# Second layer's attention outputs stored as two split parts in their own heads, and another order at the start of the last head

## The chip, the cores and the metric

The kernel runs on one core of one Trainium2 chip. The metric is the device time of one execution in microseconds (us); the median of the runs shown is compared. The core has five engines that run their own queues and meet only through semaphores: TensorE (PE, with PEld for its weight loads), VectorE (DVE), ScalarE (ACT), GpSimd (POOL) and SyncE (SP, which here only issues DMAs).

## The reference

Two layers over x of 1024 tokens by 1024 features, with a residual sum after each, and a norm at the end. Layer 0 is a gated delta rule; the change does not touch it. Layer 1, which it does touch, is cut here to what matters:

```
u = rmsnorm(h, norm_w[1])
q, k, v, gate = split(u @ w_in, 4)          # 8 heads of 128
for each block of 128 queries, causal (key < query):
    z      = (q_blk @ k.T) * 128**-0.5
    log_1m = where(mask, log_sigmoid(-z), 0)
    tail   = reverse_cumsum(log_1m) - log_1m
    A      = where(mask, exp(log_sigmoid(z) + tail), 0)
    o_blk  = A @ v
h = h + (o * silu(gate)) @ w_out            # then out = rmsnorm(h, final_norm_w)
```

## The kernel before

Everything is float32. The large products are made in three matmuls each: both operands are split into an upper part rounded to fp32r and the rest (`x_hi`, `x_lo`), and hi·hi, lo·hi and hi·lo are summed in PSUM. So each tile that TensorE reads in a large product must exist as a pair of fp32r tiles: `u_hi` and `u_lo`, each 128 partitions by 8 blocks by 1024 tokens. `u_lo` shares its memory with `o_raw`, a plain float32 tile of the same shape.

Layer 1 works head by head, h = 0 to 7. `attend(h, follow)` exists once per engine (ACT L1420, DVE L1920, PE L2325) and has eight steps s = 0 to 7, one for each block of 128 queries, the widest (1024 keys) first, so step s works on 1024 − 128s keys. One step's chain runs through three engines:

- PE: `scores` (L2282) into PSUM
- DVE: `mask` of the diagonal block (L1881)
- ACT: `softplus`, three passes (L1412, L1416, L1418)
- DVE: `softplus_sum` (L1886), `scan` (L1893), `exponent` (L1900)
- ACT: `weights`, an exp (L1407)
- PE: `transpose_a` (L2295); DVE: `copy_aT` (L1908); PE: `weigh`, the product with v (L2308)

`scores(h, s+2)` reuses the PSUM banks of step s, so in PE's queue it waits for `exponent(h, s)`, and the step s+2 that it opens is in turn wanted two steps later. Each engine executes its own queue strictly in the order in which the code is written; that order is fixed by hand in `attend`.

In heads 0 to 6 (`follow` is true) PE fills the time between these pieces with the projections of the next head: two "pairs" of seven groups of 12 matmuls (L609, order p1, p6, p2, p7, p5, p4, p3). DVE adds their results (L1543), ACT and POOL split their weights (L535, L551), POOL also makes sums of the weights (L543 to L546). The last head (h = 7, `follow` is false) has no next head. There PE fills in the first two column blocks of the output product: `products(("out", 0), ...)` (L454) and `second_block` (L642), which read `u_hi` and `u_lo` block by block, block k being head k's output.

A head's result is gated by DVE: `gate_out(h, part_no)` (L1918) multiplies PSUM by `b_g` and writes half of the tokens (part 0 is the upper half, ready at step 4; part 1 the lower half, ready after step 7) to `o_row`. SP stores it to DRAM (`store_b`, L848). When the projections are all done and `u_lo` is free, SP reads the seven stored heads back to `o_raw` (L868), and in the last head ACT makes `u_hi` (`output_upper`, L1142) and DVE makes `u_lo` in place (`output_lower`, L1553), one block of 128 x 1024 in each step. Head 7 is written to `o_raw` directly and split at the end.

`bg_done` in the last head comes from ACT's Silu of the gate (L1440, between two table loads), which waits for POOL's `scale_gate` (L1064), which waits for DVE's last projection sum (the p3 take, L1543).

After the last head the "tail" runs: the other column blocks of the output product (L620), the final norm, and the stores.

## Time and profile before

| what | us |
|---|---|
| median of three runs | 1395.1 |
| lowest and highest run | 1394.11 and 1395.24 |
| the profiled execution | 1395.69 |
| its span, first to last instruction | 1394.0 |
| PE busy in that span | 1341.4 (96%) |
| DVE, ACT, POOL busy | 942.8, 666.6, 587.2 |
| mean granted TensorE clock | 0.992 |

The span begins and ends inside the execution: 1.7 us of it lie around the span. Head 6 of layer 1 lies at about 1196.2 to 1257.2 us of the span, the last head at 1257.2 to 1312 us, the tail behind that; heads 0 to 6 follow each other at a distance of about 61 us. A busy share says nothing on what is late; the waits, the order of time on each engine and the granted clock do. In the rows below "idle before" stands in square brackets with the instruction that ended it. An instruction's row may begin a little before the one ahead of it has ended.

### The profile page before, as it was taken

Reading aid. Unit: us, or ns where it says so; the run is one execution under the profiler, and the core shown is the slowest. Engines: PE = TensorE matmul, PEld = TensorE weight load, DVE = VectorE, ACT = ScalarE, POOL = GpSimd, SP = SyncE. Lnnn points to the kernel's source line nnn. Section 1 sums busy time; section 2 is a strip of 40 time slices with the busy share of each in tenths; the row PEclk is TensorE's granted clock in tenths of the full one; section 3 lists DMA queues with packets and bytes.
Section 4 is the critical chain, followed back from the end, with each engine's and each line's share of the span. In section 5 each row is a group of like instructions: output and inputs, shape, how many; then the busy total and the mean of one; then the engine's idle time right before and its main releaser. Section 6 shows DMA issues by size and latency. Waiting matters only on the chain.

```text
span 1394.0 us, 18930 instructions
## 1 busy us (share of the span) xinstructions
PE 1341.4 (96%) x7213; PEld 1079.8 (77%) x7213; DVE 942.8 (68%) x1651; ACT 666.6 (48%) x994; POOL 587.2 (42%) x384
## 2 busy tenths in 40 slices
PE   7999999999999999998998999999999999997997
PEld 5787888888888887886886678777787877775786
DVE  5587778868786868876336956776767677677413
ACT  6254435353535344355225655556555555655323
POOL 6433233332334333335214785636365463622241
PEclk9999999999999999999999999999999999999999
DMA  7210110101111011103213311112111111104433
GB/s 194 65 46 16 31 39 24 54 23 39 31 39 35 27 39 37 38 19 114 70 52 93 120 31 31 46 38 69 38 38 47 32 45 39 53 23 144 166 106 136
DMA packets 107899, 80.97 MB, mean 58 GB/s; under 512 B 2993, under 2 KB 98338, under 8 KB 107810
## 3 DMA queue, kind: packets, MB, share of 16 engines
q1 hardware_dynamic: 107810, 79.77, 19.0%
q8 instruction: 58, 0.95, 0.3%
q14 instruction: 31, 0.25, 0.1%
HBM read 62.98 MB, written 16.78 MB: 57 GB/s over the span
## 4 chain that ended last, share of the span: by engine, by line
PE 80%; DVE 11%; ACT 4%; issue 3%; DMA 1%; POOL 1%; DVEq 0%; SPq 0%; ACTq 0%
PE psum L454 26%; PE psum L609 17%; PE psum L620 5%; PE psum L2308 4%; PE psum L2282 4%; PE psum L2231 2%; PE psum L2295 2%; DVE stick L1893 2%; PE psum L2172 2%; PE psum L2219 2%; PE psum L2197 2%; PE psum L471 2%; DVE terms L1761 2%; PE psum L582 1%; PE psum L2181 1%
## 5 line engine op out<-in xcount | busy, mean ns | idle before, releaser
L454 PE MATMUL psum<-u_hi,w_hi 128*128 128x512 f32 x640 | 264.6, 413 | 6.7 <-POOL u_lo L986 3.0
L425 POOL TENSOR_TENSOR w_lo<-w_raw,w_hi 128x1024 fp32r<-128x1024 f32 (+1 forms) x57 | 137.2, 2407 | 315.1 <-ACT w_hi L420 315.1
L454 PE MATMUL psum<-u_hi,w_lo 128*128 128x512 f32 x640 | 259.8, 406 | 0.0
L454 PE MATMUL psum<-u_lo,w_hi 128*128 128x512 f32 x640 | 258.7, 404 | 0.0
L454 PEld LDWEIGHTS psum<-u_hi,w_hi 128*128 128x128 f32 x640 | 121.4, 190 | 35.1 <-issue 8.4
L454 PEld LDWEIGHTS psum<-u_hi,w_lo 128*128 128x128 f32 x640 | 121.2, 189 | 25.7 <-issue 1.9
L454 PEld LDWEIGHTS psum<-u_lo,w_hi 128*128 128x128 f32 x640 | 121.2, 189 | 23.9 <-issue 2.4
L420 ACT ACTIVATE w_hi<-w_raw 128x1024 fp32r<-128x1024 f32 (+1 forms) x57 | 58.6, 1028 | 167.5 <-PE psum L454 118.5
L1630 DVE SCALAR_TENSOR_TENSOR late<-raw,cols,late 128x1024 f32<-128x1024 f32 x72 | 118.7, 1648 | 1.9
L551 POOL TENSOR_TENSOR w_lo<-w_raw_b,w_hi 128x512 fp32r<-128x512 f32 x40 | 52.7, 1318 | 135.9 <-ACT w_hi L535 135.9
L1893 DVE TENSOR_TENSOR_SCAN stick<-soft 128x1024 f32<-128x1024 f32 (+3 forms) x64 | 103.8, 1622 | 0.2
L609 PE MATMUL psum<-u_hi,w_hi 128*128 128x512 f32 x240 | 97.9, 408 | 1.2 <-DVE b_raw L1543 1.2
L1245 ACT ACTIVATE v_new<-psum 128x128 f32<-128x128 f32 x64 | 17.7, 276 | 166.9 <-PE psum L2127 166.9
L1412 ACT ACTIVATE soft<-psum 128x1024 f32<-128x1024 f32 (+3 forms) x64 | 41.7, 651 | 111.9 <-DVE psum L1881 111.9
L609 PE MATMUL psum<-u_hi,w_lo 128*128 128x512 f32 x240 | 95.1, 396 | 0.0
L609 PE MATMUL psum<-u_lo,w_hi 128*128 128x512 f32 x240 | 94.8, 395 | 0.0
L980 POOL TENSOR_TENSOR Lb<-dec,level 128x256 f32<-128x256 f32 x48 | 61.0, 1290 | 76.6 <-PE psum L2219 50.7
L2282 PE MATMUL psum<-b_k,b_q 128*128 128x512 f32 (+1 forms) x192 | 75.3, 502 | 11.3 <-DVE stick L1900 10.7
L1543 DVE TENSOR_TENSOR b_raw<-b_raw,psum 128x512 f32<-128x512 f32 x75 | 51.2, 683 | 50.8 <-PE psum L609 50.8
L1651 DVE TENSOR_TENSOR raw<-psum,rsb 128x512 f32<-128x512 f32 x64 | 43.9, 687 | 59.1 <-PE psum L454 59.1
L551 POOL TENSOR_TENSOR w_lo<-w_raw,w_hi 128x512 fp32r<-128x512 f32 x39 | 56.3, 1445 | 55.0 <-ACT w_hi L535 54.4
L2308 PE MATMUL psum<-aT,b_v 128*128 128x128 f32 x576 | 75.6, 277 | 0.0
(290 smaller groups left out, 3203.8 us busy)
## 6 DMA issues: line engine op xcount, KB each, us to landing
w_raw<-in_a_w_in SPq DMA_DIRECT2D x33, 512.0 KB, 4.1
w_raw<-in_b_w_in SPq DMA_DIRECT2D x16, 512.0 KB, 4.8
w_raw_b<-in_b_w_in SPq DMA_DIRECT2D x16, 512.0 KB, 4.8
w_raw<-in_b_w_out SPq DMA_DIRECT2D x14, 512.0 KB, 4.2
x_stage<-in_x SPq DMA_DIRECT2D x8, 512.0 KB, 7.4
out<-fin_o SPq DMA_DIRECT2D x8, 512.0 KB, 2.6
b_rows<-o_row SPq DMA_DIRECT2D x14, 256.0 KB, 2.0
o_raw<-b_rows SPq DMA_DIRECT2D x7, 512.0 KB, 6.2
```

Source lines behind the costliest of these rows:

```text
L420: A.activation(tiles(w_hi, key), tiles(w_raw, key), ACT.Copy).then_inc(hi_done, 1)
L425: G.tensor_tensor(tiles(w_lo, key), tiles(w_raw, key), tiles(w_hi, key).bitcast(F32), ALU.subtract).then_inc(lo_done, 1)
L454: mm = PE.matmul(psum[:, half], (w_hi, w_hi, w_lo)[part][:, n % 2, k], (u_hi, u_lo, u_hi)[part][:, k, half * HALF:(half + 1) * HALF], star ...
L551: G.tensor_tensor(ring(w_lo, f), left(f), ring(w_hi, f).bitcast(F32), ALU.subtract).then_inc(s_lo, 1)
L609: mm = PE.matmul(pair_bank(p, name), ring((w_hi, w_hi, w_lo)[part], f)[:, j], right(*((u_hi, t_hi), (u_lo, t_lo), (u_hi, t_hi))[part], nam ...
L620: mm = PE.matmul(psum[:, (g - FIRST["out", 0]) % 2, 0:cols.stop - cols.start], (w_hi, w_hi, w_lo)[part][:, n % 2, k], (u_hi, u_lo, u_hi)[p ...
L980: G.tensor_tensor(packed(Lb[:, g, :, 0:SIDE], l), columns(half_of(dec, g), l, 0), mask.broadcast_to((P, 4, *mask.shape[2:])), ALU.mult).th ...
L1543: V.tensor_tensor(dst, so_far, pair_bank(p, name), ALU.add).then_inc(pair_dve, 1)
L1630: V.scalar_tensor_tensor(out=conv[:, s], in0=tap, scalar=by, in1=conv[:, s], op0=ALU.mult, op1=ALU.add).then_inc(convs.handle, 1)
L1893: V.tensor_tensor_scan(stick[:, slot, 0:w][:, ::-1], soft[:, slot, 0:w][:, ::-1], soft[:, slot, 0:w][:, ::-1], 0.0, ALU.add, ALU.bypass).t ...
L2282: mm = PE.matmul(psum[:, bk + c // HALF, 0:n], b_q[:, qb * P:(qb + 1) * P], b_k[:, c:c + n], start=True, stop=True)
L2308: mm = PE.matmul(psum[:, 7, t], b_v[:, blk, :], aT[:, s % 2, blk], start=blk == 0, stop=blk == qb)
```

## The change

The results of heads 0 to 6 are split in their own heads, not in the last. `o_part` (128 x 2 x 1024, fp32r) lies where `o_row` lay, and `o_row` now uses its first half alone: slot 0 holds the gated row and then, in place, its lower part; slot 1 holds the upper part. ACT's `output_upper(h, part_no)` and DVE's `output_lower(h, part_no)` work on halves of 512 tokens: part 0 of head h at its steps 5 (ACT) and 6 (DVE), part 1 in head h+1 at its steps 0 (ACT) and 1 (DVE). For head 6 part 1 that is the last head, step 0. `store_b` stores both parts, and waits for `output_lower` in place of `gate_out`. `load_b` reads them back to `u_lo` and `u_hi` themselves, two DMAs of 512 KB for each head: heads 0 to 3 after the group p5 of the last pair, heads 4 and 5 after all projections, head 6 after its own second store. In the last head PE waits for these DMAs (`o_back[k]`) where it waited for `u_lo_done`, and seven `output_upper` and seven `output_lower` of 128 x 1024 are gone.

Besides, the start of the last head has another order. DVE does `softplus_sum(7, 1)`, `scan(7, 1)`, `exponent(7, 1)` and `mask(7, 2)` before the p3 take and the two `scale_v`; ACT does `weights(7, 1)` right after the first weight split, before `softplus(7, 2)`. PE's and POOL's orders stay as they were.

The diff, cut to its core:

```diff
-    b_rows = nc.dram_tensor("b_rows", (H - 1, P, T), F32).ap()
+    b_rows = nc.dram_tensor("b_rows", (H - 1, P, 2, T), F32).ap()
...
-        o_row = sa("o_row", [P, 2, T])
+        row_mem = ExitStack()
+        o_row = sb("o_row", [P, 2, T], stack=row_mem)
+        row_mem.close()
+        o_part = sb("o_part", [P, 2, T], F32R, attn_mem)
...
+                if key == ("out", 0) and half == 0 and part == 0:
+                    if k < H - 1:
+                        PE.wait_ge(o_back[k], 48 if k < EARLY else 32)
+                    else:
+                        PE.wait_ge(u_lo_done, KB + 1)
...
             def store_b(h, part_no):
                 half = 1 - part_no
-                bo_done.wait(sp, h, part_no + 1)
-                sp.dma_start(b_rows[h][:, half_range(half)], o_row[:, h % 2, half_range(half)]).then_inc(o_out[h % 2], 16)
+                sp.wait_ge(bo_lo, 2 * h + part_no + 1)
+                sp.dma_start(b_rows[h][:, :, half_range(half)], o_part[:, :, half_range(half)].bitcast(F32)).then_inc(b_out[half], 16)
+
+            def load_b(k):
+                for half in range(2):
+                    sp.wait_ge(b_out[half], 16 * (k + 1))
+                for i, part in enumerate((u_lo, u_hi)):
+                    sp.dma_start(part[:, k, :].bitcast(F32), b_rows[k][:, i]).then_inc(o_back[k], 16)
...
+            sp.wait_ge(pair_ready, place(PAIRS - 1, "p5") + 1)
+            for k in range(HALF_KB):
+                load_b(k)
             sp.wait_ge(pair_ready, FACTORS)
-            for k in range(H - 1):
-                sp.wait_ge(o_out[k % 2], 16 * EARLY + 32 * (k // 2 + 1))
-                sp.dma_start(o_raw[:, k, :], b_rows[k]).then_inc(o_back[k], 16)
+            for k in range(HALF_KB, H - 2):
+                load_b(k)
+            store_b(H - 2, 1)
+            load_b(H - 2)
...
+            def output_upper(h, part_no):
+                t = half_range(1 - part_no)
+                bo_done.wait(act, h, part_no + 1)
+                A.activation(o_part[:, 1, t], o_row[:, 0, t], ACT.Copy).then_inc(bo_hi, 1)
...
                     if not follow and s == 0:
+                        output_upper(h - 1, 1)
                         split_hi(("out", 0))
+                        weights(h, 1)
...
+                    if s == 0 and follow and h > 0:
+                        output_upper(h - 1, 1)
+                    if s == 5 and follow:
+                        output_upper(h, 0)
...
+            def output_lower(h, part_no):
+                t = half_range(1 - part_no)
+                dve.wait_ge(bo_hi, 2 * h + part_no + 1)
+                V.tensor_tensor(o_part[:, 0, t], o_row[:, 0, t], o_part[:, 1, t].bitcast(F32), ALU.subtract
+                                ).then_inc(bo_lo, 1)
...
-                if 2 <= h < H - 1:
-                    dve.wait_ge(o_out[h % 2], 16 * EARLY + 32 * (h // 2))
+                if 1 <= h < H - 1:
+                    dve.wait_ge(b_out[half], 16 * h)
...
+                if not follow:
+                    softplus_sum(h, 1)
+                    scan(h, 1)
+                    exponent(h, 1)
+                    mask(h, 2)
                 ended_pair(14 * h + 10)
...
+                    if s == 1 and h > 0:
+                        output_lower(h - 1, 1)
                     if s == 4:
                         gate_out(h, 0)
+                    if s == 6:
+                        output_lower(h, 0)
```

How the queues move, at three places. First DVE at the start of the last head, from the last sum of head 6 on (L1543 is a projection sum, the second of them here the p3 take; L1873 `scale_v`; L1908 `copy_aT`; L1886, L1893, L1900 `softplus_sum`, `scan`, `exponent`; L1881 `mask`; L1553 `output_lower`). Before:

```order
L1543 TENSOR_TENSOR b_raw<-b_raw,psum 128x512 x2
L1881 TENSOR_TENSOR psum<-psum,causal 128x128
L1873 TENSOR_TENSOR b_v<-psum,rs_tok 128x512
L1908 COPY aT<-psum 128x512
L1873 TENSOR_TENSOR b_v<-psum,rs_tok 128x512
L1886 SCALAR_TENSOR_TENSOR soft<-psum,soft 128x896
L1893 SCALAR_TENSOR_TENSOR stick<-soft 128x896
L1908 COPY aT<-psum 128x512
L1900 TENSOR_TENSOR stick<-psum,stick 128x896
L1553 TENSOR_TENSOR u_lo<-o_raw,u_hi 128x1024
L1881 TENSOR_TENSOR psum<-psum,causal 128x128
```

Now the same stretch of DVE (L1571 sums, L1915, L1922, L1929 the three steps, L1910 `mask`, L1902 `scale_v`, L1937 `copy_aT`, L1582 the subtraction of `output_lower`):

```order
L1571 TENSOR_TENSOR b_raw<-b_raw,psum 128x512
L1915 SCALAR_TENSOR_TENSOR soft<-psum,soft 128x896
L1922 SCALAR_TENSOR_TENSOR stick<-soft 128x896
L1929 TENSOR_TENSOR stick<-psum,stick 128x896
L1910 TENSOR_TENSOR psum<-psum,causal 128x128
L1571 TENSOR_TENSOR b_raw<-b_raw,psum 128x512
L1902 TENSOR_TENSOR b_v<-psum,rs_tok 128x512
L1937 COPY aT<-psum 128x512
L1902 TENSOR_TENSOR b_v<-psum,rs_tok 128x512
L1937 COPY aT<-psum 128x512
L1582 TENSOR_TENSOR o_part<-o_row,o_part 128x512
L1910 TENSOR_TENSOR psum<-psum,causal 128x128
```

The three 896-wide steps went ahead of the p3 take, and a 128x512 subtraction stands where one of 128x1024 stood, before `mask(7, 3)`.

Second, ACT in the steps 0 and 1 of the last head, up to `weights(7, 2)` (L420 the second weight split, L1142 `output_upper`, L1407 `weights`, L1412 to L1418 `softplus(7, 3)`, L1440 and L1441 Silu with its two table loads). Before:

```order
L420 ACTIVATE w_hi<-w_raw 128x1024
L1142 ACTIVATE u_hi<-o_raw 128x1024
L1407 ACTIVATE stick<-stick 128x896
L1412 ACTIVATE soft<-psum 128x640
L1416 ACTIVATE soft<-soft 128x640
L1418 ACTIVATE soft<-soft 128x640
L1440 ACT_TABLE_LOAD
L1440 ACTIVATE b_g<-b_raw 128x1024
L1441 ACT_TABLE_LOAD
L1142 ACTIVATE u_hi<-o_raw 128x1024
L1407 ACTIVATE stick<-stick 128x768
```

Now the same stretch of ACT (L1430 `weights`, L1435 to L1441 `softplus`, first of step 2 and then of step 3, L426 the second weight split, L1466 and L1467 Silu):

```order
L1430 ACTIVATE stick<-stick 128x896
L1435 ACTIVATE soft<-psum 128x768
L1439 ACTIVATE soft<-soft 128x768
L1441 ACTIVATE soft<-soft 128x768
L426 ACTIVATE w_hi<-w_raw 128x1024
L1435 ACTIVATE soft<-psum 128x640
L1439 ACTIVATE soft<-soft 128x640
L1441 ACTIVATE soft<-soft 128x640
L1466 ACT_TABLE_LOAD
L1466 ACTIVATE b_g<-b_raw 128x1024
L1467 ACT_TABLE_LOAD
L1430 ACTIVATE stick<-stick 128x768
```

`weights(7, 1)` moved ahead of `softplus(7, 2)`, and the two copies to `u_hi` are gone from this stretch; the half copy that is new stands further ahead, before the first weight split.

Third, DVE at steps 6 and 7 of the heads 0 to 6, here head 6. Before:

```order
L1908 COPY aT<-psum 128x256
L1900 TENSOR_TENSOR stick<-psum,stick 128x128
L1886 SCALAR_TENSOR_TENSOR soft<-psum,soft 128x1024
L1881 TENSOR_TENSOR psum<-psum,causal 128x128
L1543 TENSOR_TENSOR b_raw<-b_raw,psum 128x512
```

Now the same stretch:

```order
L1937 COPY aT<-psum 128x256
L1929 TENSOR_TENSOR stick<-psum,stick 128x128
L1582 TENSOR_TENSOR o_part<-o_row,o_part 128x512
L1915 SCALAR_TENSOR_TENSOR soft<-psum,soft 128x1024
L1910 TENSOR_TENSOR psum<-psum,causal 128x128
L1571 TENSOR_TENSOR b_raw<-b_raw,psum 128x512
```

One subtraction of 128x512 was added ahead of the next head's `softplus_sum`.

## Rows read from the trace of the kernel before

**Rows 1.** Who waited for whom, last head: us in total, times, longest.

```profile
PE psum L2282 <- DVE stick L1900: 9.4, 4, 5.7
```

**Rows 2.** PE's waits in heads 0 to 6, 820 to 1255 us.

```profile
PE psum L2282 <- DVE stick L1900: 1.3, 7, 0.2
PE psum L609 <- DVE b_raw L1543: 1.2, 7, 0.2
```

**Rows 3.** Timeline of VectorE, start of the last head: start us, us, instruction.

```profile
1254.73 0.68 DVE L1543 TENSOR_TENSOR b_raw<-b_raw,psum 128x512 f32<-128x512 f32 x1
1257.42 0.69 DVE L1543 TENSOR_TENSOR b_raw<-b_raw,psum 128x512 f32<-128x512 f32 x1 [2.02 <-PE psum L609]
...
1259.69 0.68 DVE L1908 COPY aT<-psum 128x512 f32<-128x512 f32 x1
1260.52 0.69 DVE L1873 TENSOR_TENSOR b_v<-psum,rs_tok 128x512 f32<-128x512 f32 x1 [0.15 <-PE psum L2321]
1261.13 1.08 DVE L1886 SCALAR_TENSOR_TENSOR soft<-psum,soft 128x896 f32<-128x896 f32 x1
1262.24 2.86 DVE L1893 TENSOR_TENSOR_SCAN stick<-soft 128x896 f32<-128x896 f32 x1
...
1265.61 1.07 DVE L1900 TENSOR_TENSOR stick<-psum,stick 128x896 f32<-128x896 f32 x1
...
1269.28 0.30 DVE L1881 TENSOR_TENSOR psum<-psum,causal 128x128 f32<-128x128 f32 x1 [0.95 <-PE psum L2282]
...
1271.72 1.76 DVE L1893 TENSOR_TENSOR_SCAN stick<-soft 128x768 f32<-128x768 f32 x1
...
1274.91 0.95 DVE L1900 TENSOR_TENSOR stick<-psum,stick 128x768 f32<-128x768 f32 x1
```

**Rows 4.** Timeline of ScalarE, last `softplus` of head 6 to step 2.

```profile
1251.34 0.95 ACT L1418 ACTIVATE soft<-soft 128x896 f32<-128x896 f32 x1
...
1269.61 0.70 ACT L1412 ACTIVATE soft<-psum 128x640 f32<-128x640 f32 x1 [1.94 <-DVE psum L1881]
...
1275.54 1.06 ACT L1142 ACTIVATE u_hi<-o_raw 128x1024 fp32r<-128x1024 f32 x1
1276.50 0.83 ACT L1407 ACTIVATE stick<-stick 128x768 f32<-128x768 f32 x1
```

**Rows 5.** Timeline of TensorE, head 6 (first row) and last head.

```profile
1207.45 1.24 PE L2282 MATMUL psum<-b_k,b_q 128*128 128x512 f32 x4
...
1266.74 2.50 PE L2282 MATMUL psum<-b_k,b_q 128*128 128x512 f32 x4 [5.66 <-DVE stick L1900]
...
1277.38 0.66 PE L2295 MATMUL psum<-ident,stick 128*128 128x128 f32 x4 [0.34 <-ACT stick L1407]
```

**Rows 6.** Timeline of VectorE, head 5 step 7, head 6 steps 0 and 2.

```profile
1186.99 1.22 DVE L1886 SCALAR_TENSOR_TENSOR soft<-psum,soft 128x1024 f32<-128x1024 f32 x1 [2.41 <-ACT soft L1418]
...
1198.31 2.08 DVE L1893 TENSOR_TENSOR_SCAN stick<-soft 128x896 f32<-128x896 f32 x1
...
1217.15 0.69 DVE L1543 TENSOR_TENSOR b_raw<-b_raw,psum 128x512 f32<-128x512 f32 x1 [2.07 <-PE psum L609]
```

**Rows 7.** Timeline of GpSimd, head 5 step 6 (first row) and last head.

```profile
1186.44 1.29 POOL L546 TENSOR_TENSOR w_raw<-w_raw 128x512 f32<-128x512 f32 x1
...
1260.86 2.37 POOL L1064 TENSOR_TENSOR b_raw<-b_raw,rsb 128x1024 f32<-128x1024 f32 x1
1263.18 4.07 POOL L425 TENSOR_TENSOR w_lo<-w_raw,w_hi 128x1024 fp32r<-128x1024 f32 x1
```

**Rows 8.** Subtractions of 128x512 on VectorE by tile `t_lo`: ns min/median/max.

```profile
L1491 DVE TENSOR_TENSOR t_lo<-t_raw,t_hi x4: 684/1222/1782, 787.8 to 798.2; 128x512 fp32r<-128x512 f32 x4
```

**Rows 9.** Busy us (count) by stretch; clock, DMA share, GB/s last.

```profile
1257.15:1266.74 9.59, 3.58 (x21) 2.34 (x19) 8.46 (x10) 5.48 (x7) 8.19 (x3) 0.90 0.89 339
1266.74:1272.43 5.69, 5.69 (x24) 4.65 (x25) 4.16 (x5) 3.67 (x5) 0.51 (x1) 0.57 0.88 260
1272.43:1282.00 9.57, 6.92 (x40) 5.00 (x38) 7.57 (x10) 7.67 (x9) 0.00 (x0) 1.00 0.01 2
```

More of the change, by code:

```diff
@@ L272, in build @@
         o_out, o_back = [sem(f"o_out{i}") for i in range(2)], [sem(f"o_back{i}") for i in range(H - 1)]
+        b_out, bo_hi, bo_lo = [sem(f"b_out{i}") for i in range(2)], sem("bo_hi"), sem("bo_lo")
         oe_hi, oe_lo, ol_hi, ol_lo = sem("oe_hi"), sem("oe_lo"), sem("ol_hi"), sem("ol_lo")
@@ L449, in products @@
                     PE.wait_ge(pair_dve, 5 * (PAIRS - 1) - half)
-                if key in U_ROUND and half == 0 and part == 0:
-                    PE.wait_ge(u_lo_done, KB * U_ROUND[key] + k + 1)
+                if key == "gate" and half == 0 and part == 0:
+                    PE.wait_ge(u_lo_done, k + 1)
+                if key == ("out", 0) and half == 0 and part == 0:
[3 more added lines that the diff above has]
+                        PE.wait_ge(u_lo_done, KB + 1)
                 if key == ("early", 0) and half == 0 and part == 0:
@@ L1422, in attend @@
                 for s in range(NC):
-                    if s < NC - 1 or not follow:
+                    if follow and s < NC - 1 or not follow and s != 1:
                         weights(h, s)
@@ L1441, in attend @@
                         A.preload_act_table_set(LN_EXP)
-                    if not follow and s < H - 1:
-                        output_upper(s)
+                    if s == 0 and follow and h > 0:
+                        output_upper(h - 1, 1)
+                    if s == 5 and follow:
+                        output_upper(h, 0)
                 fill.to(2 * PAIR - GROUP)
@@ L1453, in _ @@
             bo_done.wait(act, H - 1, 2)
-            output_upper(H - 1)
+            A.activation(u_hi[:, H - 1, :], o_raw[:, H - 1, :], ACT.Copy).then_inc(u_hi_done, 1)
             arrive(act)
@@ L1548, in ended_pair @@
                     take_pair(p, name)
-            def output_lower(k):
-                dve.wait_ge(u_hi_done, KB + k + 1)
-                V.tensor_tensor(u_lo[:, k, :], o_raw[:, k, :], u_hi[:, k, :].bitcast(F32),
-                                ALU.subtract).then_inc(u_lo_done, 1)
+            def output_lower(h, part_no):
[3 more added lines that the diff above has]
+                                ).then_inc(bo_lo, 1)
             def rms_by_tokens(rnd):
@@ L1924, in attend @@
                     for s in range(NC):
-                        if s + 2 < NC:
+                        if 1 <= s < NC - 2:
                             mask(h, s + 2)
@@ L1993, in _ @@
             attend(H - 1, False)
-            output_lower(H - 1)
+            dve.wait_ge(u_hi_done, KB + 1)
+            V.tensor_tensor(u_lo[:, H - 1, :], o_raw[:, H - 1, :], u_hi[:, H - 1, :].bitcast(F32),
+                            ALU.subtract).then_inc(u_lo_done, 1)
             arrive(dve)
```

17 lines of the change are left out of this document (7 added, 10 removed).

## The prediction

> **What bounds the kernel now.** I read three views in this order: the waits of the last head and of the heads ahead of it, then the timelines of VectorE, ScalarE and TensorE where those waits lie, then the busy times and the granted clock by stretch.
>
> In heads 0 to 6 TensorE is the bound. Its two waits on VectorE come to 1.3 and 1.2 us over seven heads, 0.2 us each [rows 2]. What VectorE and ScalarE do there counts only when it pushes one of these two.
>
> The last head is another matter. There TensorE waits 9.4 us for VectorE's `exponent` before `scores`, in four pieces, the longest 5.7 [rows 1]. The long one is in step 1: `scores(7, 3)` starts at 1266.74 after 5.66 us of idle [rows 5], because `exponent(7, 1)` runs from 1265.61 to 1266.68 [rows 3]. Its 896-wide input was ready early: ScalarE's last pass on it ended at 1251.34 + 0.95 = 1252.29 [rows 4]. VectorE was free at 1254.73 + 0.68 = 1255.41, then sat 2.02 us idle until the p3 sum at 1257.42, and behind that the mask, two `scale_v` and a copy stood ahead of the three steps [rows 3]. So the wait is one of order.
>
> Behind it the chain runs from `scores(7, 3)` over the mask at 1269.28 [rows 3], ScalarE's `softplus(7, 3)` at 1269.61, the Silu, a copy to `u_hi` at 1275.54 and `weights(7, 2)` at 1276.50 [rows 4] to the transposes at 1277.38 [rows 5].
>
> **The order at the start of the last head.** VectorE's queue, by bare lengths from 1255.41: `softplus_sum` 1.08 [rows 3] to 1256.49; `scan` 2.08, as wide as in head 6 [rows 6], to 1258.57; `exponent` 1.07 to 1259.64; mask 0.30 to 1259.94; p3 sum 0.69 to 1260.63; `scale_v` 0.69 to 1261.32; copy 0.68 to 1262.00 [rows 3]. TensorE's second transposes wait for the first `scale_v`; in before the second `scale_v` began 0.15 us after VectorE was free for that reason [rows 3], so nearly nothing is added: `scale_v` 0.69 and copy 0.68 to 1263.37. Then the half subtraction, 0.68 at best [rows 8], to 1264.05, and mask(7, 3). That is 1269.28 − 1264.05 = 5.2 us earlier. Rows on VectorE start up to 0.1 us before the row ahead ends (the second `scale_v` began at 1260.52 for 0.69, the next row at 1261.13 [rows 3]), which could give 0.6 more. `scores(7, 3)` must be there too: it stands behind the transposes, which need the first copy (1262.00), and takes 1.24 us at full clock [rows 5], with the transposes some 0.6 more, so to about 1263.9.
>
> The p3 sum is 2.5 us later than before. Who waits for it: POOL's `scale_gate`, and behind that the Silu. POOL reached `scale_gate` at 1260.86 after its weight split [rows 7], so the sum's end at 1260.63 costs nothing, and its 2.37 us end at 1263.2, ahead of the Silu.
>
> ScalarE, too, must be free for `softplus(7, 3)`: from `exponent`'s end at 1259.64 it does `weights(7, 1)`, the three 768-wide passes and the second split, five rows of at most 1.06 us [rows 4], so 1264.9 at worst, 4.7 us ahead of 1269.61. The 640-wide row of 0.70 and the 896-wide one of 0.95 [rows 4] put the 768-wide near 0.83, which gives 1264.1 or 1264.2. Both queues say 5.3 us, which I take.
>
> **The copies that go.** Seven `output_upper` of 1.06 us leave ScalarE's last head and seven `output_lower` leave VectorE's. Only one stands on the path: the copy at 1275.54 delays `weights(7, 2)` by 1276.50 − 1275.54 = 0.96 us [rows 4]. The subtractions stand behind the `exponent` that TensorE waits for, and the other copies ahead of a `weights` that waits for that `exponent` anyway, so both lie beside TensorE's own work of a step; I count them at 0, and if that cover were gone one copy would be 1.06 us. Sum at the transposes of step 2: 5.3 + 0.96 = 6.3 us earlier, so 1271.1 for 1277.38.
>
> The other way into step 2 is `exponent(7, 2)`. From mask(7, 3) at 1264.05: 0.30, copy 0.68, a 768-wide sum (as `exponent`, 0.95), `scan` 1.76, a copy of at most 0.68, `exponent` 0.95 [rows 3] end at 1269.4, 6.5 us before 1274.91 + 0.95 = 1275.86. `scores(7, 4)` behind it takes under 1.24 us [rows 5], so it is through before 1270.7 and is not late. From step 2 on nothing in the three queues is reordered, and every later wait moves along.
>
> **The port rule against the trace.** The last head's `scan` took 2.86 us while POOL's `scale_gate` ran to 1263.23, against 2.08 for the same width [rows 3, 6, 7]; POOL's split behind it took 4.07 [rows 7]. Equal subtractions on VectorE took from 684 to 1782 ns [rows 8]. The Trainium skill, "SBUF — State Buffer" (Terms), says why it is so: VectorE and GpSimd arbitrate for a shared port pair that one holds for a full instruction while the other fully blocks. The trace agrees in the sizes above. By that rule the new subtractions, with two SBUF inputs, are the dangerous part of this change; what they would cost is the slower rival below.
>
> **What the heads 0 to 6 pay.** Each gets two half copies on ScalarE and two half subtractions on VectorE; the latter are bounded by 0.68 and 1.78 us [rows 8], the former by nothing and the 1.06 us of a full copy [rows 4]. The step 6 subtraction lies in the 2.41 us in which VectorE waits for ScalarE before 1186.99 [rows 6]; even 1.78 fits. The step 1 subtraction lies after the `aT` copy, before sums of which the second waits 2.07 us for TensorE [rows 6]. I take 0 for all, below it nothing, since no instruction leaves these heads; above it 7 × 0.68 = 4.8 us, if one of the two shows in each head.
>
> **DMA.** Stores double, and are waited for by `gate_out` of the next head, about 50 us later. The read-back is 14 × 512 KB = 7.3 MB; at the 339 GB/s of [rows 9] that is 22 us, from the end of p5, two groups of 12 matmuls or some 6 us ahead of the p3 sum, so from 1251 to 1273, with head 6's store and load behind it some 10 us more. TensorE wants block 0, loaded first, in step 1 after `scores(7, 3)`, and block 6 in step 7, six steps or over 25 us later. So 0; if it came late, each us would be one of TensorE. SP's weight loads for the tail now stand behind it, but are wanted after 1300.
>
> **Sum.** 1394.0 − 6.3 = 1387.7 us of span, and 1395.69 − 6.3 = 1389.4 for that execution. That execution lies 0.6 above the median, so I predict 1395.1 − 6.3 = 1388.8.
>
> **Rivals.** *Half clock stays.* After the 5.66 us of idle the granted clock was 0.57 in 1266.74 to 1272.43, so the lower level, 1.2 GHz, for most of it, and `scores` took 2.50 for 1.24 [rows 5, 9]. I assumed it gone, as idle is now under 2 us in one piece and the stretch after 1272.43, 6.92 of 9.57 us busy, kept full clock [rows 9]. If it fell anyway, 1.3 us of `scores` are given back, and the transposes and products of step 1 (5.7 us in before at mostly half clock) cost, I estimate, 0.6 more: gain 4.4, 1390.7.
>
> *The heads show one subtraction each.* 4.8 us less gain: 1.5, so 1393.6. For it speaks that ScalarE and VectorE must meet once more in each step 1 and 6; against it the idle times of [rows 6].
>
> *Slower: the port at step 6.* In heads 0 to 5 POOL's three weight sums run back to back up to 1186.44 + 1.29 = 1187.73 [rows 7], over the gap in which the subtraction is to lie. If VectorE is held off until the last of them ends, the subtraction ends at 1188.4, and `softplus_sum` starts 1.4 us late. The scan, the `exponent` and the sum that TensorE waits for at the end of each head [rows 2] are behind it, with no slack: 6 × 1.4 = 8.5 us lost, 2.2 slower, 1397.3. It decides from 6.3/6 = 1.05 us a head on. Against it: it needs VectorE to lose to all three, and losing to one (up to 1.78 us) still fits.
>
> *Nothing is gained because the read-back is late:* it would need 20 us more than [rows 9] give; under 1 in 100.
>
> **How the numbers follow.** Forecast 0.66, half clock 0.16, one subtraction in each head 0.11, slower 0.07. A measurement of this kernel tells 0.2% (2.8 us) from no change. Forecast and half clock are faster: 0.82; one subtraction is within 0.2%: 0.11; slower 0.07. The range: below, 0.6 of overlapping rows and 2 us for what I did not see, 1386.2; above, past the half clock and to partial exposure, 1393.0.
>
> **What would show it.** `scores(7, 3)` near 1262.7 after under 2 us of idle; mask(7, 3) near 1264, the transposes of step 2 near 1271, the last head about 48.7 us long for 55; heads still 61 us apart, with TensorE's waits there at 0.2. I am wrong if the heads grow, if a DMA ends a wait of TensorE in the last head, or if step 2 still waits on ScalarE's Silu because `scale_gate` came late.

## The result, and the profile after

The changed kernel took 1387.76 us, the kernel before, beside it on the same chip, 1395.1 (medians of five runs each): a ratio of 0.995, with an interval of 0.9936 to 0.9964. That is 7.3 us or 0.5% faster; forecast were 1388.8 and 6.3 us. One of the changed kernel's five runs took 3321.61 us; it counts in the median, which is 1387.3 without it, and not in the ratio. The profiled execution has a span of 1385.9 us where before has 1394.0, at a mean granted clock of 0.995 for 0.992.

Two views show where the time went. First TensorE's waits, of the last head (1257 to 1312 us) and of heads 0 to 6 (820 to 1255 us): us in total, times, longest. L2324 is now the line of `scores`, L619 that of the projection groups, L2337 the transposes, L2363 the transposes of v.

```profile
PE psum L2324 <- DVE stick L1929: 4.3, 3, 2.1
PE psum L2363 <- DVE b_v L1902: 1.5, 1, 1.5
...
PE psum L2337 <- ACT stick L1430: 0.4, 1, 0.4
...
PE psum L619 <- DVE b_raw L1571: 1.4, 7, 0.2
PE psum L2324 <- DVE stick L1929: 1.3, 7, 0.2
```

In the last head the wait ahead of `scores` went from 9.4 to 4.3 us and its longest piece from 5.7 to 2.1 [rows 1]; 1.5 us came back as a wait for `scale_v`. In heads 0 to 6 nothing changed [rows 2].

Second the timeline of all engines at the start of the last head: start us, us, instruction, idle before it. L1582 is the half subtraction, L1910 `mask`, L431 GpSimd's split of the weights, L1086 its `scale_gate`, L1947 `gate_out`.

```profile
1252.88 0.68 DVE L1947 TENSOR_TENSOR o_row<-psum,b_g 128x512 f32<-128x512 f32 x1
...
1253.60 0.63 ACT L1165 ACTIVATE o_part<-o_row 128x512 fp32r<-128x512 f32 x1
1254.07 1.08 DVE L1915 SCALAR_TENSOR_TENSOR soft<-psum,soft 128x896 f32<-128x896 f32 x1
1255.19 2.02 DVE L1922 TENSOR_TENSOR_SCAN stick<-soft 128x896 f32<-128x896 f32 x1
...
1257.25 1.09 DVE L1929 TENSOR_TENSOR stick<-psum,stick 128x896 f32<-128x896 f32 x1
...
1258.45 0.68 DVE L1571 TENSOR_TENSOR b_raw<-b_raw,psum 128x512 f32<-128x512 f32 x1
...
1259.67 2.37 POOL L1086 TENSOR_TENSOR b_raw<-b_raw,rsb 128x1024 f32<-128x1024 f32 x1
...
1260.88 1.25 PE L2324 MATMUL psum<-b_k,b_q 128*128 128x512 f32 x4
...
1261.69 0.90 DVE L1582 TENSOR_TENSOR o_part<-o_row,o_part 128x512 fp32r<-128x512 f32 x1
...
1262.51 0.28 DVE L1910 TENSOR_TENSOR psum<-psum,causal 128x128 f32<-128x128 f32 x1
...
1262.80 2.38 POOL L431 TENSOR_TENSOR w_lo<-w_raw,w_hi 128x1024 fp32r<-128x1024 f32 x1 [0.77 <-ACT w_hi L426]
1262.83 0.70 ACT L1435 ACTIVATE soft<-psum 128x640 f32<-128x640 f32 x1
1263.31 0.94 DVE L1915 SCALAR_TENSOR_TENSOR soft<-psum,soft 128x768 f32<-128x768 f32 x1
...
1264.28 2.52 DVE L1922 TENSOR_TENSOR_SCAN stick<-soft 128x768 f32<-128x768 f32 x1
...
1268.75 0.84 ACT L1430 ACTIVATE stick<-stick 128x768 f32<-128x768 f32 x1
...
1269.65 0.66 PE L2337 MATMUL psum<-ident,stick 128*128 128x128 f32 x4 [0.35 <-ACT stick L1430]
```

The three wide steps of step 1 now fill the time in which VectorE sat idle [rows 3]; `scores` runs at 1260.88 in 1.25 us where it ran at 1266.74 in 2.50 [rows 5]. One detail decides much of what follows: the half subtraction starts at 1261.69, 1.11 us ahead of GpSimd's split of the weights at 1262.80, and ends at 1262.59. GpSimd's `scale_gate` ran to 1262.04, so the two overlap at its start, and it took 0.90 us for 0.68.

By stretch (PE, PEld, DVE, ACT and POOL busy with counts, then granted clock, DMA share, GB/s) the clock no longer falls; the second row answers to the 0.57 in [rows 9].

```profile
1255.95:1265.56 9.61, 8.10 (x51) 6.33 (x50) 9.39 (x13) 8.00 (x10) 7.07 (x3) 1.00 1.02 415
1265.56:1271.62 6.06, 3.59 (x24) 2.52 (x23) 4.13 (x6) 5.85 (x7) 0.00 (x0) 1.00 0.64 241
1271.62:1281.00 9.38, 7.49 (x42) 5.66 (x40) 6.21 (x10) 2.27 (x4) 0.00 (x0) 1.00 0.72 215
```

**A measure for the experiments.** Profiled spans of equal work differ by 2 us ahead of the change's part: the first `gate_out` of layer 1 started at 869.66 in before, 868.29 in the changed kernel and 867.42 when it was profiled again. So each trace is measured from the start of `gate_out(6, 1)` to the start of `gate_out(7, 0)`, called the stretch here. In before:

```profile
1254.12 0.68 DVE L1918 TENSOR_TENSOR o_row<-psum,b_g 128x512 f32<-128x512 f32 x1
...
1291.55 0.69 DVE L1918 TENSOR_TENSOR o_raw<-psum,b_g 128x512 f32<-128x512 f32 x1 [0.42 <-PE psum L2308]
```

That is 37.43 us; in the changed kernel it is 1283.81 − 1252.88 = 30.93, and 30.92 when profiled again. The span's 8.1 us are then 1.37 ahead of layer 1's heads, −0.13 in them (384.46 and 384.59 us from the first `gate_out` to this one), 6.50 in the stretch, 0.36 behind it.

A second mark inside the stretch is the start of the transposes of step 2: 23.26 us into it in before (1277.38 − 1254.12), 16.77 in the changed kernel (1269.65 − 1252.88). From there to the end of the stretch it is 14.1 to 14.2 us wherever the transposes and the product of step 2 ran at full clock, and 14.8 to 16.3 where they did not; so the mark leaves out what the clock did behind it. In the changed kernel, in the order alone and in e8 to e11 below these transposes wait for ScalarE, which works without a gap from `softplus(7, 3)` on, so there TensorE's clock ahead of the mark has no part in it either.

The ratios in the table are to runs of before beside each kernel, whose medians were 1393.4 to 1393.7; against these the changed kernel, run again, is 6.4 us faster.

| kernel | median us | ratio to before, 95% | stretch us | of it ahead of the transposes of step 2 |
|---|---|---|---|---|
| before | 1395.1 | | 37.43 | 23.26 |
| changed, again | 1387.19 | 0.9936 to 0.9963 | 30.92 | 16.75 |
| order alone (e1) | 1393.43 | 0.9986 to 1.0004 | 36.99 | 21.38 |
| split alone (e2) | 1393.04 | 0.9984 to 1.0002 | 36.89 | 22.78 |
| split, PE kept busy (e6) | 1393.16 | 0.9987 to 1.0005 | 37.06 | 21.24 |
| order, block 0 later (e7) | 1392.95 | 0.9983 to 1.0001 | 35.09 | 21.01 |
| order, short subtractions (e8) | 1393.82 | 0.9986 to 1.0005 | 36.59 | 20.34 |
| order, short copies (e9) | 1393.38 | 0.9989 to 1.0008 | 35.33 | 20.54 |
| order, both short (e10) | 1391.82 | 0.9974 to 0.9993 | 34.93 | 19.50 |
| the same, copy first (e11) | 1388.84 | 0.994 to 0.9973 | 30.95 | 16.79 |
| changed, read-back late (e3) | 1388.24, one run | | 30.88 | 16.72 |
| changed, subtraction later (e5) | 1386.72 | 0.9929 to 0.9956 | 30.59 | 16.44 |
| changed, four more subtractions (e4) | 1410.35 | 1.0102 to 1.013 | 32.13 | 16.76 |

### The profile page after: what moved, and what is told of

The parts are those of the page before. It is cut to its first block, busy times and chain, and to the rows that moved or that the text cites. A ratio compares the mean times of both kernels' runs of the same rounds, so it can differ in the third digit from the quotient of the medians.

```text
span 1385.9 us, 18957 instructions
## 1 busy us (share of the span) xinstructions
PE 1337.0 (96%) x7213; PEld 1076.7 (78%) x7213; DVE 944.9 (68%) x1658; ACT 666.6 (48%) x1001; POOL 587.5 (42%) x384
## 4 chain that ended last, share of the span: by engine, by line
PE 80%; DVE 12%; ACT 3%; issue 3%; DMA 1%; POOL 0%; DVEq 0%; SPq 0%; ACTq 0%
PE psum L464 26%; PE psum L619 17%; PE psum L630 5%; PE psum L2350 4%; PE psum L2324 3%; PE psum L2273 2%; PE psum L2337 2%; PE psum L2214 2%; DVE stick L1922 2%; PE psum L2261 2%; PE psum L2239 2%; PE psum L481 2%; DVE terms L1790 2%; PE psum L592 1%; PE psum L2198 1%
## 5 line engine op out<-in xcount | busy, mean ns | idle before, releaser
L431 POOL TENSOR_TENSOR w_lo<-w_raw,w_hi 128x1024 fp32r<-128x1024 f32 (+1 forms) x57 | 135.5, 2377 | 308.1 <-ACT w_hi L426 308.1
L426 ACT ACTIVATE w_hi<-w_raw 128x1024 fp32r<-128x1024 f32 (+1 forms) x57 | 58.6, 1028 | 165.2 <-PE psum L464 117.3
L1922 DVE TENSOR_TENSOR_SCAN stick<-soft 128x1024 f32<-128x1024 f32 (+3 forms) x64 | 103.8, 1623 | 0.2
L619 PE MATMUL psum<-u_hi,w_hi 128*128 128x512 f32 x240 | 98.0, 408 | 1.4 <-DVE b_raw L1571 1.4
L1268 ACT ACTIVATE v_new<-psum 128x128 f32<-128x128 f32 x64 | 17.7, 276 | 167.4 <-PE psum L2169 167.4
L619 PE MATMUL psum<-u_hi,w_lo 128*128 128x512 f32 x240 | 95.0, 396 | 0.0
L619 PE MATMUL psum<-u_lo,w_hi 128*128 128x512 f32 x240 | 94.8, 395 | 0.0
L1435 ACT ACTIVATE soft<-psum 128x1024 f32<-128x1024 f32 (+3 forms) x64 | 41.7, 651 | 108.1 <-DVE psum L1910 107.9
L1571 DVE TENSOR_TENSOR b_raw<-b_raw,psum 128x512 f32<-128x512 f32 x75 | 51.1, 682 | 45.9 <-PE psum L619 45.9
L2324 PE MATMUL psum<-b_k,b_q 128*128 128x512 f32 (+1 forms) x192 | 74.1, 494 | 6.3 <-DVE stick L1929 5.7
```

The source lines that it names most:

```text
L426: A.activation(tiles(w_hi, key), tiles(w_raw, key), ACT.Copy).then_inc(hi_done, 1)
L431: G.tensor_tensor(tiles(w_lo, key), tiles(w_raw, key), tiles(w_hi, key).bitcast(F32), ALU.subtract).then_inc(lo_done, 1)
L619: mm = PE.matmul(pair_bank(p, name), ring((w_hi, w_hi, w_lo)[part], f)[:, j], right(*((u_hi, t_hi), (u_lo, t_lo), (u_hi, t_hi))[part], nam ...
L1571: V.tensor_tensor(dst, so_far, pair_bank(p, name), ALU.add).then_inc(pair_dve, 1)
L1922: V.tensor_tensor_scan(stick[:, slot, 0:w][:, ::-1], soft[:, slot, 0:w][:, ::-1], soft[:, slot, 0:w][:, ::-1], 0.0, ALU.add, ALU.bypass).t ...
L2324: mm = PE.matmul(psum[:, bk + c // HALF, 0:n], b_q[:, qb * P:(qb + 1) * P], b_k[:, c:c + n], start=True, stop=True)
```

## The experiments

**Each half of the change by itself, and the whole again** (the changed kernel unaltered). The order alone is the kernel before with the four steps moved; the split alone is the changed kernel without this (cut to the lines that move):

```diff
+                if not follow:
+                    softplus_sum(h, 1)
+                    scan(h, 1)
+                    exponent(h, 1)
+                    mask(h, 2)
...
                     if not follow and s == 0:
                         split_hi(("out", 0))
+                        weights(h, 1)
```

> The changed kernel once more, beside the parts of it. My theory (the last head gives all of the gain, 6.5 us between its first projection sum and the split of head 7's output, and what the profiled execution was ahead in layer 0 and the tail, 1.6 us, is the spread between executions): ratio 0.995, 1388 us, the last head again 6 to 7 us shorter, and the part ahead of layer 1 anywhere within 1.5 us of before. Rival (something ahead of the last head also got faster): the start of head 0's gating again 1.2 us or more ahead of the kernel before.

> The kernel before with the new order at the start of the last head alone; the split stays in the last head. My theory: the order lets scores(7,3) start near 1262.5, but mask(7,3) on VectorE now stands behind the split of block 0, which waits for ScalarE's copy behind the second weight split (to about 1265), so it starts at about 1266.5 for 1269.3; 2.7 us gained, 1392.4 us. Full clock through step 1. Rival A (the order is worth its 5.3 us whatever the split does): 1389.8. Rival B (the order is worth nothing without the split): 1395.

> The changed kernel with the old order at the start of the last head; the split is in the own heads. My theory: scores(7,3) is late as before, 5.6 us of idle on TensorE, the granted clock falls in step 1 as before, and of the copy of 0.96 us that goes before weights(7,2) only 0.4 us are gained, since exponent(7,2) and scores(7,4) end 0.4 us before the transposes of step 2 and have not moved: 1394.7 us, within 0.2% of before. Rival A (the split is the main part, since it takes 17 us of work out of the last head): 1391 or less. Rival B (the new copies and subtractions cost something in heads 0 to 6): 1397 or more.

The order alone took 0.44 us off the stretch (2.7 were expected), the split alone 0.54, both together 6.50; by their times neither half can be told from before. The two do not add; each is worth nearly nothing without the other. For the split that is plain: the wait of 5.65 us ahead of `scores` stands as before. Of the 0.96 us of the copy, 0.48 showed at the transposes of step 2 (22.78 us into the stretch for 23.26), because `weights(7, 2)` then waits for VectorE: in the split alone

```profile
1264.52 2.50 PE L2317 MATMUL psum<-b_k,b_q 128*128 128x512 f32 x4 [5.65 <-DVE stick L1928]
...
1273.67 0.84 ACT L1430 ACTIVATE stick<-stick 128x768 f32<-128x768 f32 x1 [0.36 <-DVE stick L1928]
```

The order alone is the riddle. It has no long wait ahead of `scores`, which runs at full clock at 1259.73, yet `mask(7, 3)` comes 13.29 us into the stretch and not 9.63:

```profile
1261.65 2.35 POOL L425 TENSOR_TENSOR w_lo<-w_raw,w_hi 128x1024 fp32r<-128x1024 f32 x1 [0.78 <-ACT w_hi L420]
...
1262.55 2.53 DVE L1554 TENSOR_TENSOR u_lo<-o_raw,u_hi 128x1024 fp32r<-128x1024 f32 x1 [1.93 <-ACT u_hi L1142]
1265.01 0.29 DVE L1882 TENSOR_TENSOR psum<-psum,causal 128x128 f32<-128x128 f32 x1
...
1265.23 0.47 PE L454 MATMUL psum<-u_hi,w_hi 128*128 128x512 f32 x1 [2.04 <-DVE u_lo L1554]
```

Ahead of the mask stands the full subtraction of block 0, which waits 1.93 us for ScalarE's copy and then takes 2.53 us beside GpSimd; TensorE waits for it too. Behind it the granted clock was 0.50 from 1266.7 to 1272.4. At the transposes of step 2 the order alone is 1.88 us ahead of before (21.38 for 23.26), and most of that is lost behind them, where these transposes and the product ran at the lower clock.

**Is it the clock?** The split alone, with 22 matmuls added in the long wait, whose results nothing reads:

```diff
+                    if not follow and s == 0:
+                        for _ in range(22):
+                            PE.matmul(psum[:, 1], t_hi[:, 0, 0, 0:P], t_hi[:, 0, 0, :], start=True, stop=True)
```

> The split alone (old order in the last head), with 22 more matmuls of 512 columns on TensorE, into a PSUM bank that is free then, in the 5.65 us in which it waits before scores(7,3); they are not part of the result. My theory (the half clock behind that wait costs time of its own): granted clock 1.00 through step 1, scores(7,3) 1.25 us for 2.50 and the weigh 1.95 for 2.79, exponent(7,2) 2.4 us and weights(7,2) 1.6 us earlier, so the measure between the two gate_out rows falls from 36.9 to 35.2 and the time by 1.6 us, to 1391.5. Rival A (TensorE's clock is not on the path, as the mask chain on VectorE and ScalarE is): 36.9. Rival B (the extra matmuls delay scores(7,3)): 37.5 or more.

No gain: 37.06. Full clock held over the first wait, and `scores` took 1.35 us for 2.50. But two later waits were followed by slow work:

```profile
1273.24 1.12 PE L2317 MATMUL psum<-b_k,b_q 128*128 128x512 f32 x2 [1.52 <-DVE stick L1928]
...
1274.99 1.08 PE L2330 MATMUL psum<-ident,stick 128*128 128x128 f32 x4 [0.62 <-ACT stick L1430]
1275.86 2.98 PE L2343 MATMUL psum<-aT,b_v 128*128 128x128 f32 x14
```

The transposes and the product took 0.66 and 1.73 us in the changed kernel. Filling the one wait brought the transposes of step 2 1.54 us forward (21.24 for 22.78), and the slower work behind lost it again: it moved the slow part and did not remove it.

**Is it block 0's place?** The order alone, block 0's subtraction one step later:

```diff
+                        if s == 1:
+                            output_lower(0)
                         copy_aT(h, s, 1)
                         if 1 <= s < NC - 1:
                             exponent(h, s + 1)
-                        if s + 1 < NC:
                             output_lower(s)
```

> The order alone (as in the run before, with the split in the last head), but VectorE's split of block 0 moved from ahead of mask(7,3) to behind scan(7,2). Measure: from the start of head 6's second gate_out to the start of head 7's first one, 37.4 us before, 30.9 in the changed kernel, 37.0 with the order alone. My theory (the split of block 0 ahead of mask(7,3) is what ate the order's gain): mask(7,3) starts 9.6 us after the first mark, as in the changed kernel, not 13.3; then the split of block 0 holds TensorE's products of step 1 up and the copy of block 1 stands before weights(7,2), so the transposes of step 2 start at about 19.7 for 23.3 before: 34 us at full clock, 35 if it falls to half in step 1 or 2; 1390 to 1391 us. Rival (ScalarE's copies ate it): still 36.5 or more, 1393.

Part of it at most: the stretch is 35.09, so 1.90 us less, but only 0.37 of that lies ahead of the transposes of step 2 (21.01 for 21.38); the rest is the clock, which was full behind them. The mask came at 9.29 us, but now TensorE waited for `u_lo`, with the transposes of step 1 queued behind:

```profile
1268.72 0.59 PE L454 MATMUL psum<-u_hi,w_hi 128*128 128x512 f32 x1 [3.70 <-DVE u_lo L1554]
```

**Length, copy or place?** The order alone with the last head's seven subtractions (e8), its seven copies (e9) or both (e10) cut from 1024 to 32 columns (with short subtractions the products also read `u_hi` for `u_lo`):

```diff
-                A.activation(u_hi[:, k, :], o_raw[:, k, :], ACT.Copy).then_inc(u_hi_done, 1)
+                w = T if k == H - 1 else 32
+                A.activation(u_hi[:, k, 0:w], o_raw[:, k, 0:w], ACT.Copy).then_inc(u_hi_done, 1)
...
-                V.tensor_tensor(u_lo[:, k, :], o_raw[:, k, :], u_hi[:, k, :].bitcast(F32),
+                w = T if k == H - 1 else 32
+                V.tensor_tensor(u_lo[:, k, 0:w], o_raw[:, k, 0:w], u_hi[:, k, 0:w].bitcast(F32),
```

> The other order alone, with ScalarE's whole copies kept in the last head but VectorE's seven subtractions there cut to 32 of 1024 columns (the products then read the upper part twice, so the lower part of the attention output is left out). The measure is the stretch from the start of gate_out(6,1) to the start of gate_out(7,0): 37.4 us before, 37.0 with the order alone, 30.9 with order and split. Theory A, VectorE's whole subtractions ate the order's gain (the first of them stood 2.53 us ahead of mask(7,3) and behind 1.93 us of waiting for the copy), ScalarE's copies cost about the 0.96 us of the one ahead of weights(7,2): 32 to 33 us. Theory B, the waits for ScalarE's copies ate it: 35 to 36 us.

> The other order alone, with VectorE's whole subtractions kept in the last head but ScalarE's seven copies cut to 32 of 1024 columns (the rest of the upper part is left as it was, so the result is another). Theory A, the subtractions cost: 35 to 36 us from gate_out(6,1) to gate_out(7,0). Theory B, the copies and the waits for them cost: 31.5 to 33 us.

> The other order alone, with copies and subtractions of the last head both cut to 32 columns (the same parts of the result are left out); stores and read-back stay as before the change. Theories A and B: within 0.5 us of the changed kernel's 30.9 us, so a median near 1387.5. Theory C, something else of the split carries the gain (the rows that come back as operands, their transfers, the earlier store): 34 us or more, a median over 1390.

Theories A and B fell: 32 to 33 us with short subtractions and 31.5 to 33 with short copies were expected, and 36.59 and 35.33 came. What each is worth shows at the transposes of step 2, here of the order alone, of e8 and of e9, with the first subtraction of e8 and e9 ahead of them:

```profile
1273.10 1.12 PE L2303 MATMUL psum<-ident,stick 128*128 128x128 f32 x4 [1.11 <-ACT stick L1407]
```

```profile
1262.95 1.50 DVE L1555 TENSOR_TENSOR u_lo<-o_raw,u_hi 128x32 fp32r<-128x32 f32 x1 [1.93 <-ACT u_hi L1142]
...
1272.46 1.12 PE L2304 MATMUL psum<-ident,stick 128*128 128x128 f32 x4 [1.88 <-ACT stick L1407]
```

```profile
1263.65 3.35 DVE L1555 TENSOR_TENSOR u_lo<-o_raw,u_hi 128x1024 fp32r<-128x1024 f32 x1 [1.11 <-ACT u_hi L1143]
...
1274.19 1.12 PE L2304 MATMUL psum<-ident,stick 128*128 128x128 f32 x4 [0.56 <-ACT stick L1408]
```

The subtractions' length is worth 21.38 − 20.34 = 1.04 us there, the copies 21.38 − 20.54 = 0.84, both together 21.38 − 19.50 = 1.88. In the stretch they show as 0.40 and 1.66, because the lower clock behind that mark cost more in e8 (2.1 us over the changed kernel) than in the order alone (1.45) and less in e9 (0.6). With both gone, 34.93 − 30.93 = 4.0 us were still missing, which is theory C's number, but the trace of that kernel (e10) shows another cause than the one theory C named:

```profile
1261.65 2.35 POOL L425 TENSOR_TENSOR w_lo<-w_raw,w_hi 128x1024 fp32r<-128x1024 f32 x1 [0.83 <-ACT w_hi L420]
1261.72 2.32 DVE L1556 TENSOR_TENSOR u_lo<-o_raw,u_hi 128x32 fp32r<-128x32 f32 x1 [1.11 <-ACT u_hi L1143]
1263.96 0.29 DVE L1884 TENSOR_TENSOR psum<-psum,causal 128x128 f32<-128x128 f32 x1
...
1268.87 1.12 PE L2292 MATMUL psum<-b_k,b_q 128*128 128x512 f32 x2 [2.73 <-DVE stick L1903]
...
1270.47 0.19 DVE L1556 TENSOR_TENSOR u_lo<-o_raw,u_hi 128x32 fp32r<-128x32 f32 x1 [1.66 <-ACT u_hi L1143]
...
1271.22 1.11 PE L2305 MATMUL psum<-ident,stick 128*128 128x128 f32 x4 [1.23 <-ACT stick L1408]
```

A subtraction of 32 columns takes 0.19 us in step 2 and 2.32 in step 1. It started 0.07 us behind GpSimd's instruction and ended at 1264.04, when that one ended (1264.00). In e8 it started at 1262.95, GpSimd's instruction ended at 1264.39, and it took 1.50, to 1264.45. Nor does it matter when it starts: in e8 and e10 it started 10.83 and 10.00 us into the stretch and ended at 12.33 and 12.32, and the full one of the order alone and of e9 started at the same two places and ended at 13.36 and 13.35. So it waits until GpSimd is through, and its own length comes on top. And it always meets GpSimd there, since ScalarE's copy for it stands in ScalarE's queue right behind the copy of the weights that releases GpSimd.

**That copy first** (e11). e10 with one line moved:

```diff
                     if not follow and s == 0:
+                        output_upper(0)
                         split_hi(("out", 1))
...
-                    if not follow and s < H - 1:
+                    if not follow and 0 < s < H - 1:
                         output_upper(s)
```

> The kernel before this one (the other order alone, copies and subtractions of the last head cut to 32 columns, which leaves out the rest of them) with one line moved: ScalarE's copy for block 0 stands ahead of its copy of the weights that releases GpSimd's last instruction, not behind it. Theory, GpSimd's running instruction held VectorE's 32-column subtraction for 2.3 us, because the copy behind the weights' copy always lets GpSimd start first: the subtraction then ends before GpSimd's last instruction starts and takes under 0.6 us, mask(7,3) comes some 10.2 us after the start of gate_out(6,1) and not 12.24, and the stretch from gate_out(6,1) to gate_out(7,0) falls from 34.9 us to 31 to 32, near the changed kernel's 30.9; median near 1388. Rival, the missing 4 us are in the split's rows and transfers: the stretch stays at 34 to 35 us wherever the subtraction stands, median near 1391.8.

```profile
1262.73 0.19 DVE L1557 TENSOR_TENSOR u_lo<-o_raw,u_hi 128x32 fp32r<-128x32 f32 x1 [0.16 <-ACT u_hi L1143]
...
1262.96 0.30 DVE L1885 TENSOR_TENSOR psum<-psum,causal 128x128 f32<-128x128 f32 x1
...
1263.72 2.39 POOL L425 TENSOR_TENSOR w_lo<-w_raw,w_hi 128x1024 fp32r<-128x1024 f32 x1 [0.92 <-ACT w_hi L420]
...
1269.10 1.12 PE L2293 MATMUL psum<-b_k,b_q 128*128 128x512 f32 x2 [2.22 <-DVE stick L1904]
...
1270.47 0.66 PE L2306 MATMUL psum<-ident,stick 128*128 128x128 f32 x4 [0.25 <-ACT stick L1408]
```

The stretch is 30.95, the changed kernel's. The subtraction took 0.19, the mask came 9.28 us into the stretch (10.2 was expected) for 12.24, and the transposes of step 2 ran at full clock. So of the order's lost 6.06 us, 2.71 are the place of that subtraction (19.50 to 16.79, e10 to e11), 0.84 the copies and 1.04 the subtractions' length, and 1.45 are the lower clock behind. They add up to 6.04, and in the changed kernel all four are gone. The move of e11 takes two things away at once, of which the hold by GpSimd is the larger (2.13 us, 0.19 for 2.32); the other is VectorE's wait for the copy (0.16 for 1.11). e11 stores and reads back as before does, so the split's rows and transfers have no part in it. Not run was the order alone with this copy first and nothing cut, so what the place gives to a kernel with its whole result is not shown.

**The changed kernel's own doubtful places.** Its last half subtraction behind `exponent(7, 2)`, with ScalarE's weights copy moved to step 2:

```diff
-                    if not follow and s == 0:
+                    if not follow and s == 2:
                         split_hi(("out", 1))
...
-                        if s == 0:
+                        if s == 1:
                             output_lower(h - 1, 1)
```

> The changed kernel with two more moves in the last head: VectorE's half subtraction goes from ahead of mask(7,3) to behind exponent(7,2), and ScalarE's second weight split from ahead of softplus(7,3) to behind softplus(7,4), with GpSimd's part of it behind that. My theory: mask(7,3) and softplus(7,3) start 0.4 us earlier and scan(7,2), no longer held off by GpSimd's split, takes 1.76 us for 2.52; weights(7,2) 0.4 us earlier: 30.5 us between the two gate_out rows for 30.9, 1387 us, not to be told from the changed kernel by its time. Rival (the second split or the store of head 6 then come too late): 31.5 or more.

The stretch is 30.59 and the median 1386.72, the fastest of all, though its interval overlaps the changed kernel's. The mask comes 9.29 us into the stretch for 9.63: those 0.34 us are the half subtraction, which no longer stands ahead of it. The `scan` took 1.76 us for 2.52, as expected with GpSimd's split no longer beside it:

```profile
1263.32 1.76 DVE L1922 TENSOR_TENSOR_SCAN stick<-soft 128x768 f32<-128x768 f32 x1
```

That gave nothing more: `weights(7, 2)` goes by ScalarE's own queue and came 0.32 us earlier.

The read-back of blocks 0 to 5 behind all projection matmuls, not from p5 on:

```diff
-            sp.wait_ge(pair_ready, place(PAIRS - 1, "p5") + 1)
-            for k in range(HALF_KB):
-                load_b(k)
...
-            for k in range(HALF_KB, H - 2):
+            for k in range(H - 2):
                 load_b(k)
```

> The changed kernel with all twelve read-backs of heads 0 to 5 issued after the last projection group, none after p5, so the first about 6 us later. My theory: block 0 lands about 5 us after its issue and is still there before TensorE's products of step 1 want it, and every later block has more time: 30.9 us between the two gate_out rows, no DMA among TensorE's waits, 1387 to 1388. Rival (the early read-back is needed): TensorE waits 1 to 3 us for block 0, 32 to 34 us.

The loads were issued from 1256.61 to 1262.09 where the changed kernel issued them from 1249.90 to 1257.48, and the stretch stayed at 30.88: the DMA cost nothing and had at least 4 us to spare.

Four more half subtractions in step 6 of heads 0 to 6, whose result nothing uses, at the place where the slower rival put its loss:

```diff
+                        for i in range(4):
+                            if h + i: dve.wait_ge(more, 4 * h + i)
+                            V.tensor_tensor(o_part[:, 1, 0:HALF], rsb[:, 0:HALF], rsb[:, HALF:T], ALU.subtract
+                                            ).then_inc(more, 1)
```

> The changed kernel with four more subtractions of 128x512 on VectorE at step 6 of the heads 0 to 6; they work on other data and change no result. My theory: 1.8 us of VectorE's idle time are left there behind the one subtraction; four more of about 0.7 us are 2.8 to 2.9, so the next head's softplus_sum starts 1.0 to 1.1 us late, nothing behind it has slack, and each of seven heads grows by that: 7 to 8 us slower than the changed kernel, about 1395.5, with TensorE's wait for the projection sum at the end of each head at 1.2 to 1.3 us. Rival A (there is slack behind it): 1388. Rival B (the port shared with GpSimd adds to it in heads 0 to 5): more than 2 us a head, 1402 or more.

Slower than before by 1.16%, about 16 us, and than the changed kernel by 1410.35 − 1387.19 = 23.2 us: the theory's 7 to 8 us were far too few, and rival B's 1402 or more is what came. The first two rows are of a head in which GpSimd makes its weight sums, the third of head 6, in which it makes none:

```profile
1199.46 5.30 DVE L2014 TENSOR_TENSOR o_part<-rsb 128x512 fp32r<-128x512 f32 x4
...
1205.28 1.22 DVE L1916 SCALAR_TENSOR_TENSOR soft<-psum,soft 128x1024 f32<-128x1024 f32 x1
...
1264.11 2.85 DVE L2014 TENSOR_TENSOR o_part<-rsb 128x512 fp32r<-128x512 f32 x4
```

Alone four take 2.85 us, beside GpSimd 5.30; `softplus_sum` then starts without idle, and TensorE's wait for `b_raw` rose from 1.4 to 17.7 us. The 2.45 us more beside GpSimd make 14.7 us in six heads; with the theory's 7 to 8 and 1.2 of lower clock in the last head, that comes to about the 23.2. So the price of meeting GpSimd is paid in the heads, too, once the slack there is used up.

## Why the prediction was right, and which step was not

- **The order, 5.3 us, with `scores` near 1262.7 and the mask near 1264.** Right as placed in the changed kernel: from the start of `gate_out(6, 1)` the mask was forecast 9.93 us on and came at 9.63, `scores` 8.6 and came at 8.00 (rows overlap, as the text allowed). Transposes of step 2: forecast 1271.1 − 1254.12 = 16.98, measured 16.77.
- **"the subtractions ... and the other copies ... I count them at 0".** This is the step that failed, without hurting the sum. It was worked out in the old order, where they lie behind the `exponent` that TensorE waits for (e2 agrees: 0.54 us in all). In the new order the same copies and subtractions cost 6.06 us, 4.6 of them ahead of the transposes of step 2 and 1.45 of lower clock behind. The working put the half subtraction into VectorE's queue "0.68 at best" and thereby already took the split for granted; so the split was charged 0.96 and the order 5.3, where either alone gives 0.5. That GpSimd's split would not catch the half subtraction was not worked out. It missed it by 1.11 us, and as far as the 5.3 rests on that, it was luck.
- **The port rule.** The Trainium skill's "SBUF — State Buffer" (Terms) was weighed at step 6 of the heads, where one subtraction lost only to one of GpSimd's instructions (1.18 us for 0.68) and still fitted in the gap. It mattered at the place where the prediction did not look, the first subtraction of the last head: held for the rest of one GpSimd instruction in e1, e8, e9 (3.35 us, from 1263.65 to 1267.00) and e10. The trace agrees with the rule, up to 2.32 us for an instruction of 0.19.
- **`scale_gate` and the late p3 sum, 0.** Right: the sum at 1258.45 ended ahead of GpSimd's start on `scale_gate` at 1259.67.
- **Heads 0 to 6, 0.** Right: TensorE's waits there are the same, and the heads took 0.13 us more in all. The subtraction of step 6 took 1.18 us and left 1.31 idle of the 2.41 us in [rows 6]:

```profile
1183.22 1.18 DVE L1582 TENSOR_TENSOR o_part<-o_row,o_part 128x512 fp32r<-128x512 f32 x1
1185.71 1.22 DVE L1915 SCALAR_TENSOR_TENSOR soft<-psum,soft 128x1024 f32<-128x1024 f32 x1 [1.31 <-ACT soft L1441]
```

- **DMA, 0.** Right (e3); no DMA ends a wait of TensorE in the last head.
- **Half clock.** Right that it goes: 1.00 throughout in the changed kernel. It was nearer than the text says, and one wait was 2.12 us for "under 2 us". In e10 the clock fell for the transposes and the product of step 2 (1.11 and 2.60 us for 0.66 and 1.73), which is 1.3 us; the waits ahead were 2.73 and 1.23 us for 2.12 and 0.35 in the changed kernel. But the waits do not settle it. With four more subtractions in the heads (e4), the last head has the changed kernel's order and the same wait of 2.12 us, reaches the transposes of step 2 at the same place, and yet they and the product took 1.11 and 2.53 us:

```profile
1290.42 1.11 PE L2345 MATMUL psum<-ident,stick 128*128 128x128 f32 x4
```

  Why the clock fell there stays open, so that it held in the changed kernel is measured and not explained.
- **The size.** 6.3 forecast for the last head, 6.50 measured in the stretch. The median moved by 7.3, and by 6.4 when both were run again; the rest lies within what the runs scatter.

## What to carry to other kernels

When a change has two parts, work out each part's cost in the order that the other part leaves, not in the old one; here each half alone was worth 0.5 us and both 6.5. And compare kernels at a mark ahead of the place where TensorE's clock differs: the clock alone moved the stretch by up to 2.1 us here and hid more than half of what the shorter subtractions gave. An instruction on VectorE that reads and writes SBUF alone should be placed by what GpSimd is doing at that moment: cutting it to a thirty-second of its columns saved 1.0 us, and letting the short one start before GpSimd 2.7. And to let it start earlier, look one queue further back, at what stands ahead of the instruction that releases it.
